# One root per tile and another order at the end of a hybrid attention and state-space block

## The edit

VectorE takes the gain of the low halves of tiles 2 and 3 ahead of the addition of P5's first part. The joint root of tiles 2 and 3 becomes one root for each, and VectorE forms each inverse right behind that tile's last addition. ScalarE scales the low half of a tile behind that tile's root. At the end tile 0's high half is scaled ahead of tile 1's inverse, and SP stores tile 0 ahead of tile 1.

```diff
-            for i in (2, 3, 1, 0):
-                if i != 1:
-                    sp.wait_ge(y_ready[i], 1)
-                    sp.dma_start(out[0, P * i:P * i + P, 0:512], r_sb[:, i, 0:512]).then_inc(stored, 16)
-                sp.wait_ge(y_high_ready[i], 1)
-                sp.dma_start(out[0, P * i:P * i + P, 512:1024], r_sb[:, i, 512:1024]).then_inc(stored, 16)
+            for i, h in ((2, 0), (2, 1), (3, 0), (3, 1), (0, 1), (0, 0), (1, 1)):
+                sp.wait_ge((y_ready, y_high_ready)[h][i], 1)
+                sp.dma_start(out[0, P * i:P * i + P, 512 * h:512 * h + 512], r_sb[:, i, 512 * h:512 * h + 512]).then_inc(stored, 16)
             sp.wait_ge(stored, 2 * 16 * NT)
...
+            def tile_root(i, n, count, parts):
+
+                ac.wait_ge(fin_sq, count)
+                ac.wait_ge(part_done, parts)
+                nc.scalar.activation(rms[:, 2, i:i + 1], ssq4[:, i, n:n + 1], ACT.Sqrt, scale=1.0 / D, bias=fin_part[:, 0, i:i + 1])\
+                    .then_inc(fin_sqrt, 1)
+
+            ac.wait_ge(rg_done, 2)
             for t in range(2):
                 wait_read(ac, f"P5_{t}", 1)
                 square(2 + t, high, 1)
-            ac.wait_ge(part_done, 2)
-            nc.scalar.activation(rms[:, 2, 2:4], rms[:, 0, 2:4], ACT.Sqrt).then_inc(fin_sqrt, 1)
...
-            ac.wait_ge(rg_done, 2)
-            scale_low(2, 1)
+                tile_root(2 + t, 1, 5 + t, 1)
+                scale_low(2 + t, t + 1)
             wait_drained(ac, "P3_0")
             square(0, high, 1)
-            last_root(0, 1, 7)
+            tile_root(0, 1, 7, 1)
             wait_drained(ac, "P3_1a")
             square(1, slice(512, 768), 1)
-            scale_low(3, 1)
             wait_drained(ac, "P3_1b")
             square(1, slice(768, 1024), 2)
-            ac.wait_ge(part_done, 3)
-            last_root(1, 2, 9)
-            scale_low(0, 2)
-            scale_low(1, 3)
+            tile_root(1, 2, 9, 2)
+            scale_low(0, 3)
+            scale_low(1, 4)
...
             mean_so_far(slice(0, NT), ssq4[:, :, 0])
+            times_gain(slice(2, 4), low)
             add_product("P5_0", 2, high, [("P6_0", 2)])
-            times_gain(slice(2, 4), low)
+            inv = inverse(0, 2, 1, 5)
+            scaled_by_gain(2, high, inv, y_high_ready[2])
             add_product("P5_1", 3, high, [("P6_1", 2)])
             add_product("P5_1", 1, high, [("P6_1", 3)])
-            ve.wait_ge(fin_sq, 6)
-            V.scalar_tensor_tensor(out=rms[:, 0, 2:4], in0=ssq4[:, 2:4, 1], scalar=1.0 / D, in1=fin_part[:, 0, 2:4],
-                                   op0=MUL, op1=ADD).then_inc(part_done, 1)
-            ve.wait_ge(part_done, 2)
-            ts(rms[:, 1, 2:4], rms[:, 0, 2:4], -0.5, None, MUL)
-            inverse_root(fin_sqrt, 1, 2, 4, root_done, 1)
+            inv_3 = inverse(1, 3, 1, 6)
             add_product("P3_0", 0, high, [("P6_0", 3)])
-            scaled_by_gain(2, high, rms[:, 3, 2:3], y_high_ready[2])
+            scaled_by_gain(3, high, inv_3, y_high_ready[3])
             add_product("P3_1a", 1, slice(512, 768), [("P5_1", 2)])
-            scaled_by_gain(3, high, rms[:, 3, 3:4], y_high_ready[3])
+            inv_0 = inverse(2, 0, 1, 7)
             add_product("P3_1b", 1, slice(768, 1024), [("P5_1", 2)])
...
-            inv_0 = inverse(1, 0, 1, 7)
-            inv = inverse(2, 1, 2, 9)
+            scaled_by_gain(0, high, inv_0, y_high_ready[0])
+            inv = inverse(3, 1, 2, 9)
             scaled_by_gain(1, high, inv, y_high_ready[1])
-            scaled_by_gain(0, high, inv_0, y_high_ready[0])
```

More of the change, by code:

```diff
@@ L1174, in _, with scale_low @@
                 square(2 + t, low, 0)
+            def scale_low(i, roots):
+                ac.wait_ge(root_done, roots)
+                nc.scalar.activation(r_sb[:, i, low], r_sb[:, i, low], ACT.Copy, scale=rms[:, 3, i:i + 1]).then_inc(y_ready[i], 1)
+            def tile_root(i, n, count, parts):
[4 more added lines that the diff above has]
+            ac.wait_ge(rg_done, 2)
             for t in range(2):
@@ L2227, in _ @@
                                    op0=MUL, op1=ADD).then_inc(part_done, 1)
-            ve.wait_ge(part_done, 3)
+            ve.wait_ge(part_done, 2)
             ts(fin_part[:, 1, 1:2], fin_part[:, 0, 1:2], -0.5, None, MUL)
-            inv_0 = inverse(1, 0, 1, 7)
-            inv = inverse(2, 1, 2, 9)
+            scaled_by_gain(0, high, inv_0, y_high_ready[0])
+            inv = inverse(3, 1, 2, 9)
             scaled_by_gain(1, high, inv, y_high_ready[1])
-            scaled_by_gain(0, high, inv_0, y_high_ready[0])
 def shape_constants():
```

## What the kernel has to compute

```python
merged = jax.nn.sigmoid(mg_a) * branch_a + jax.nn.sigmoid(mg_b) * branch_b
x = x + merged @ w_out[l]
...
def rmsnorm(x, g):
    xf = x.astype(jnp.float32)
    y = xf * lax.rsqrt(jnp.mean(xf * xf, axis=-1, keepdims=True) + RMS_EPS)
    return (y * g.astype(jnp.float32)).astype(x.dtype)
```

## Baseline

| | before |
|---|---|
| time, median of 3 runs (lowest to highest) | 421.72 us (421.60 to 421.86) |
| the profiled execution: time, span | 421.85 us, 420.0 us |
| TensorE busy | 403.4 us, 96% of the span |
| VectorE busy | 318.8 us, 76% |
| ScalarE busy | 209.5 us, 50% |
| last matmul starts | 411.97 us |
| issue of the last store begins, on SP's queue | 416.42 us |

### Profiler output for the unedited kernel

The page is one execution under the profiler, slowest core; times in us unless marked ns, Lnnn a source line. Parts: engine busy times, 40 slices in busy tenths (PEclk is TensorE's granted clock), DMA queues, the critical chain, the costliest instruction groups (busy, mean ns, idle before and its releaser), DMA issues.

```text
span 420.0 us, 7286 instructions
## 1 busy us (share of the span) xinstructions
PE 403.4 (96%) x2660; PEld 330.4 (79%) x2660; DVE 318.8 (76%) x712; ACT 209.5 (50%) x404; POOL 119.9 (29%) x158
## 2 busy tenths in 40 slices
PE   5899999999999999999999999999999999999992
PEld 4688888889778886777787778888888888887882
DVE  2779999899989999998998911172294387689995
ACT  6743497831455369887766632222222222356524
POOL 0364443265349830426251267300000000000000
PEclk9999999999999999999999999999999999999997
DMA  8996991833752147300110115986633333331005
GB/s 286 145 250 180 159 284 43 236 80 101 210 141 51 53 88 179 86 1 2 51 48 6 50 51 163 364 224 200 201 100 101 101 83 90 103 126 51 0 0 201
DMA packets 72835, 51.36 MB, mean 122 GB/s; under 512 B 20945, under 2 KB 65633, under 8 KB 72801
## 3 DMA queue, kind: packets, MB, share of 16 engines
q1 hardware_dynamic: 72496, 50.57, 45.6%
q10 hardware_dynamic: 304, 0.33, 0.2%
HBM read 46.37 MB, written 4.19 MB: 120 GB/s over the span
## 4 chain that ended last, share of the span: by engine, by line
PE 55%; DVE 31%; SPq 5%; ACT 3%; issue 3%; DMA 1%; DVEq 0%
PE bank L1214 16%; PE bank L1216 15%; PE bank L1215 15%; DVE bank L1640 6%; DVE X L1640 5%; PE bank L1497 3%; PE bank L1518 3%; PE bank L1479 2%; DVE prob L1987 2%; SPq L636 1%; DVE s5p L1640 1%; ACT prob L1079 1%; DVE pwt L1640 1%; DVE prob L2010 1%; DMA d_on_diagonal<-in_s_d 1%
## 5 line engine op out<-in xcount | busy, mean ns | idle before, releaser
L1214 PE MATMUL bank<-hT_lo,w_hi 128*128 128x512 f32 x288 | 114.8, 399 | 1.3 <-DVE hT_lo L1680 1.1
L1216 PE MATMUL bank<-hT_hi,w_hi 128*128 128x512 f32 x288 | 112.3, 390 | 0.0
L1215 PE MATMUL bank<-hT_hi,w_lo 128*128 128x512 f32 x288 | 112.2, 390 | 0.0
L819 POOL TENSOR_TENSOR w_lo<-raw,w_hi 128x256 fp32r<-128x256 f32 (+2 forms) x120 | 85.2, 741 | 83.1 <-ACT w_hi L868 72.4
L868 ACT ACTIVATE w_hi<-raw 128x1024 fp32r<-128x1024 f32 (+2 forms) x49 | 51.0, 1041 | 46.4 <-PE bank L1216 45.8
L1214 PEld LDWEIGHTS bank<-hT_lo,w_hi 128*128 128x128 f32 x288 | 54.1, 188 | 14.8 <-issue 3.0
L1216 PEld LDWEIGHTS bank<-hT_hi,w_hi 128*128 128x128 f32 x288 | 54.1, 188 | 11.6
L1215 PEld LDWEIGHTS bank<-hT_hi,w_lo 128*128 128x128 f32 x288 | 54.1, 188 | 10.5
L1079 ACT ACTIVATE prob<-prob,nmax 128x128 f32<-128x128 f32 (+2 forms) x64 | 35.1, 551 | 9.3 <-DVE nmax L1987 9.3
L1141 ACT ACTIVATE tmp<-bank 128x512 f32<-128x512 f32 x16 | 9.6, 598 | 59.0 <-PE bank L1216 56.5
L2089 DVE TENSOR_TENSOR w_lo<-raw,w_hi 128x1024 fp32r<-128x1024 f32 x18 | 22.0, 1225 | 13.9 <-ACT w_hi L868 13.8
(11 more groups left out here) (306 smaller groups left out, 792.0 us busy)
## 6 DMA issues: line engine op xcount, KB each, us to landing
raw<-in_w_in SPq DMA_DIRECT2D x28, 512.0 KB, 4.1
raw<-in_w_in SPq DMA_DIRECT2D x16, 256.0 KB, 4.0
b<-in_w_out SPq DMA_DIRECT2D x4, 1024.0 KB, 7.6
raw<-in_w_out SPq DMA_DIRECT2D x6, 512.0 KB, 3.8
x_sb<-in_x SPq DMA_DIRECT2D x4, 512.0 KB, 5.2
raw<-in_w_proj_s SPq DMA_DIRECT2D x4, 512.0 KB, 3.4
raw<-in_w_proj_nsa SPq DMA_DIRECT2D x8, 256.0 KB, 4.1
r_sb<-in_x SPq DMA_DIRECT2D x1, 2048.0 KB, 8.5
```

The costliest lines, as they stand in the source:

```text
L819: ins = nc.gpsimd.tensor_tensor(lo[:, ks, cs], whole[:, ks, cs], hi[:, ks, cs].bitcast(F32), ALU.subtract)
L1214: nc.tensor.matmul(dst, w[0], x[1], start=first, stop=False, skip_group_check=True)
L1215: nc.tensor.matmul(dst, w[1], x[0], start=False, stop=False, skip_group_check=True)
L1216: return nc.tensor.matmul(dst, w[0], x[0], start=False, stop=last, skip_group_check=True)
```

## Expected

TensorE was taken to set the pace up to the last matmuls, then VectorE, ScalarE and the stores. Tile 1 ready 2.3 us later, less about 1.4 for fewer stores, nets about 1 us slower: 422.7 us, range 422.0 to 423.4.

## Measured

New time over old: 1.0018, so close to no change.

| | before | after |
|---|---|---|
| time, median (lowest to highest) | 421.66 us (421.31 to 422.00), 19 runs | 422.39 us (422.18 to 422.89), 19 runs |
| ratio, 95% interval | | 1.0018 (1.0012 to 1.0025) |
| the profiled execution's span | 420.0 us | 420.7 us |
| VectorE's mean over the first sums starts | 404.80 | 404.68 |
| tile 2's high half: scaling starts | 410.49 | 408.78 |

The change makes the kernel slower by 0.73 us, or 0.18%. VectorE's mean over the first sums is the last instruction that stands alike in both, so I count from there. Tile 1 is ready 10.74 us behind it in the kernel before and 12.83 us behind it in the changed kernel: 2.09 later. From there to the end of the span it takes 4.46 us in the kernel before and 3.19 us in the changed one: 1.27 less. The changed kernel's profile also reached the stretch 0.12 us earlier.

The account below looks back on a forecast made before the run.

Parts of the forecast that it names:

- VectorE sets the pace, and the last quarter product is added 2.5 us later: VectorE, up to the last quarter's addition: waiting for ScalarE's roots, it adds at 414.8 us instead of 412.29, 2.5 later.
- each tile's root ahead of the next addition: VectorE's queue, tiles 2 and 3: each whole root precedes the next addition, so VectorE waits for ScalarE; square 0.76, root 0.29.
- Tile 1 is ready 2.3 us later: Behind the last quarter's addition: mean, tile 0's scaling, tile 1's inverse and scaling make tile 1 ready at about 417.85.
- The trip: VectorE to ScalarE and back for tile 2: from 405.20 us, gain (1.22), addition, square, root, inverse; scaling starts at 408.9.
- The last stretch ahead of the quarter: VectorE from 412.1 us, after tile 3's trip: addition, scaling, quarter addition, tile 0's inverse; last quarter added at 414.8.
- Two stores instead of four give back about 1.4 us: Kernel's end: tile 0's two stores have already left, so two remain, about 1.4 us less transfer.
- Net 1 us slower, 422.7 us, slower by over 0.2% as the likeliest: Whole kernel: about 1 us slower, 422.7 us; chance of slower by over 0.2% 0.63, within 0.2% 0.28.
- TensorE waits some 0.6 us, hidden: TensorE waits some 0.6 us for the first of VectorE's additions after the trip's start, which VectorE's own delay hides.
- The way to the other side: VectorE's waits overlap waits for TensorE: last quarter added at about 412.3, time about 420.4 us; faster by over 0.2%: 0.09.

## Review

### Why the prediction was right, and which terms were off

**The main cause of the outcome.** VectorE works through its instructions in order, and the change puts tile 2's inverse, which needs ScalarE's square and root, ahead of additions that were ready. VectorE stands still for 0.84 and 0.18 us there. With the gain of tiles 2 and 3 put back behind tile 2's addition, so that it fills this wait, the changed kernel took 421.40 us instead of 422.39: the wait is worth 1.0 us, more than the whole loss of 0.73. The second half of the cause is that the other part of the change, tile 0 scaled and stored ahead of tile 1 at the end, gives time back: put on the kernel before alone it brought 420.96 us instead of 421.65, and taken out of the changed kernel it made 423.51 of 422.39.

**VectorE sets the pace, and the last quarter product is added 2.5 us later.** It was 2.32 later, counted from VectorE's mean over the first sums, the last instruction that stands alike in both kernels. By the timelines these are 1.06 for the wait behind tile 2's addition (the quarter is added 9.81 us behind the mean, and 8.75 in the kernel where the gain fills the wait); about 0.48 for two separate inverses of tiles 2 and 3 in place of a joint one, with their remaining waits; 0.92 for tile 0's inverse, which came ahead of the quarter; less 0.14 in which VectorE had waited for TensorE. The last three are read from the timelines, and no run took one of them alone.

In the changed kernel VectorE's addition for tile 3, which started at 409.45, had had its product since 406.52, and it did not pass the waiting inverse of tile 2. The Trainium skill, "PSUM — Partial Sum Buffer", section "Engine vs sequencer instructions", says that the queues of VectorE, ScalarE and GpSimd are strict FIFO. This trace agrees.

The prediction put each tile's root ahead of the next addition. That holds for tile 2 alone: tile 3's inverse has one more addition ahead of it, and its first wait was 0.19 us instead of 0.84.

**Tile 1 is ready 2.3 us later.** It was 2.1. The trip that starts with the gain and runs through addition, square, root and inverse to tile 2's scaling took 3.71 us against 3.70, but two of its steps were off and cancel, which is luck: the gain took 1.15 from start to start and not 1.22, and ScalarE's square began 0.76 behind the start of the addition and not 0.69. The last stretch ahead of the quarter was put too long: an addition, a scaling, a quarter addition and tile 0's inverse were put at 0.69, 0.71, 0.42 and 0.87, 2.69 in all, and took 0.61, 0.66, 0.33 and 0.92 from start to start, 2.52 in all. For the additions I had taken whole durations, but the next instruction starts 0.08 to 0.09 us before the profiled end of an addition.

**Two stores instead of four give back about 1.4 us.** The time from tile 1's readiness to the end of the span measured 3.19 us instead of 4.46, so 1.27. In the kernel before, the changed kernel and four variants of them it was 4.5 with four stores still to be issued and 3.2 with two. The bytes alone agree with the sum: from tile 1's readiness to the last bytes it took 3.61 us before and 2.24 after, 1.37 less. The other 0.1 lies between the last bytes and the end of the span, and what makes it is not shown.

**Net 1 us slower, 422.7 us, slower by over 0.2% as the likeliest.** The direction and the mechanism held and the range had the time, 422.39 us. The net was mis-sized: 0.73, so the loss is 0.18% and fell just within 0.2%, which had a chance of 0.28; its interval, 0.12% to 0.25%, reaches to both sides of that bound. The delay of tile 1 was put 0.2 us too long and the time given back 0.1 too long; these errors are small and partly cancel, but the difference of the two terms is under 1 us.

**TensorE waits some 0.6 us, hidden.** P3, the last product, shares a bank with P5 and waits for VectorE's addition of P5; its first matmul started 0.64 us late. Hidden it was, as the last product lay ready for 1.65 us. Its price where nothing hides it is 0.73: the kernel before with only the gain moved ahead of that addition took 422.38 us.

**The way to the other side** asked that VectorE's waits fall into time in which it would have waited for TensorE. They did not. In the kernel before, VectorE's instruction ahead of the last quarter was this scaling:

```profile
411.49 0.74 DVE L2175 SCALAR_TENSOR_TENSOR r_sb<-r_sb,rms,gfin 128x512 f32<-128x512 f32 x1
```

The quarter's addition started 0.80 us behind it, where a scaling takes 0.66 from start to start. So VectorE had only 0.14 us of such time there.

### What to carry to other kernels

Putting one tile's whole dependent chain into an in-order queue makes that tile early and what stands behind it late: from the same starting point tile 2's high half was scaled 1.6 us earlier and tile 3's 1.2 later. Put independent work of the length of the trip to the other engine behind the instruction that starts the trip, as the gain (1.15 us against a wait of 1.02) does here. Look at which transfers are left when the last result is ready: shortening that run from four stores to two paid 0.7 us on the kernel before even though the last result itself came 0.65 later. Judge two opposite parts of a change apart. Here one part cost 1.4 to 1.9 us and the other gave 0.7 to 1.1, and the total of 0.73 told neither. The fastest kernel measured is the one before with the new end alone, at 420.96 us.

### What the runs showed of the hardware

A short wait cost TensorE more than its idle time. In the kernel before with only the gain moved ahead, the profile shows 0.49 us of idle time ahead of P3. P3's first matmul started 0.88 us behind its predecessor, where 0.23 is the usual step, and the one behind it started 0.30 later. Together these two steps are 0.72 over the usual, so a wait that looks like half a microsecond cost 0.72, close to the 0.73 that the kernel lost. The clock granted in this stretch stayed at full speed (1.00, the level of 2.4 GHz), so the loss is not one of the clock.

From the start of the first store's issue to its first bytes it took about 0.85 us in the changed kernel: the issue starts at 409.53 and takes 0.33 us, and the bytes begin to move at about 410.38. The Trainium skill, "DMA: Bandwidth & Descriptors", section "Latency and other measured facts", gives about 0.6 us to the first byte for a DMA of this kind. Counted from the end of the issue, this trace has about 0.5, and from its start 0.85.
